# Which engine computes the lower halves of the feed-forward weights: VectorE and GpSimd in a fixed division, or VectorE alone

**Profiler page.** How to read it: one execution, slowest core, us unless ns; L and a number is a source line. 1 busy time by engine, 2 the same in 40 slices (tenths; PEclk the granted TensorE clock), 3 DMA queues, 4 the chain that set the end, 5 groups by cost and what they waited for, 6 DMA issues and landing times.

```text
span 716.1 us, 8005 instructions; the slowest of 8 cores (712.4 to 716.1 us)
## 1 busy us (share of the span) xinstructions
PE 638.7 (89%) x3013; PEld 413.7 (58%) x3013; DVE 634.8 (89%) x496; ACT 434.1 (61%) x373; POOL 526.3 (73%) x195
## 2 busy tenths in 40 slices
PE   1589988999999865889999999999999999899894
PEld 1576866878888433455555555555545555455562
DVE  6979679788889898989999999999996799899695
ACT  5624665566657545556767676666764666665662
POOL 3924154323227287659999999999998999999994
PEclk9779999999999987999999999999999999999998
DMA  8939659444378928649999999999998999999501
GB/s 241 332 87 332 217 121 335 168 184 173 124 258 289 349 91 281 247 176 330 329 334 350 344 334 334 337 345 342 332 337 304 329 336 338 347 346 329 201 1 33
DMA packets 31176, 190.05 MB, mean 265 GB/s; under 512 B 3705, under 2 KB 6497, under 8 KB 9049
## 3 DMA queue, kind: packets, MB, share of 16 engines
q1 hardware_dynamic: 30190, 188.49, 77.8%
q10 hardware_dynamic: 948, 1.04, 0.6%
HBM read 187.96 MB, written 1.80 MB: 265 GB/s over the span
## 4 chain that ended last, share of the span: by engine, by line
PE 47%; DVE 20%; POOL 19%; ACT 6%; issue 4%; DMA 2%; SPq 1%; ACTq 0%; DVEq 0%
PE ps L514 38%; POOL w_lo L958 18%; DVE w_lo L994 5%; PE ps L497 4%; DMA x_raw<-x_t 2%; PE ps L575 2%; DVE xp L1097 2%; DVE xc L1080 2%; ACT w_hi L753 1%; DVE conv_out L1084 1%; DVE xp L1104 1%; ACT L794 1%; DVE u_lo L1261 1%; DVE x_lo L1038 1%; SPq L423 1%
## 5 line engine op out<-in xcount | busy, mean ns | idle before, releaser
L958 POOL TENSOR_TENSOR w_lo<-w_raw,w_hi 128x768 fp32r<-128x768 f32 (+1 forms) x172 | 496.7, 2920 | 169.3 <-ACT w_hi L753 169.3
L994 DVE TENSOR_TENSOR w_lo<-w_raw,w_hi 128x1280 fp32r<-128x1280 f32 (+1 forms) x172 | 441.0, 2593 | 27.9 <-ACT w_hi L753 25.2
L753 ACT ACTIVATE w_hi<-w_raw 128x2048 fp32r<-128x2048 f32 x172 | 326.2, 1912 | 124.0 <-PE ps L514 108.3
L514 PE MATMUL ps<-w_hi,hid_lo 128*72 128x512 f32 x256 | 102.3, 399 | 0.0
L514 PE MATMUL ps<-w_hi,hid_hi 128*72 128x512 f32 x256 | 102.1, 399 | 0.0
L514 PE MATMUL ps<-w_hi,u_hi 128*72 128x512 f32 x256 | 101.3, 396 | 0.1
L514 PE MATMUL ps<-w_hi,u_lo 128*72 128x512 f32 x256 | 100.6, 393 | 0.0
L514 PE MATMUL ps<-w_lo,hid_hi 128*72 128x512 f32 x256 | 71.0, 399 | 8.7 <-POOL w_lo L958 5.3
L497 PE MATMUL ps<-x_hi,w_hi 128*128 128x268 f32 x256 | 57.5, 308 | 23.9 <-ACT w_hi L753 14.5
L514 PE MATMUL ps<-w_lo,u_hi 128*72 128x512 f32 x256 | 71.3, 400 | 5.0 <-DVE w_lo L994 0.7
L497 PEld LDWEIGHTS ps<-x_hi,w_hi 128*128 128x128 f32 x256 | 43.2, 202 | 25.9 <-ACT w_hi L753 14.5
(11 more groups left out here) (204 smaller groups left out, 650.8 us busy)
## 6 DMA issues: line engine op xcount, KB each, us to landing
w_raw<-weights SPq DMA_DIRECT2D x172, 1024.0 KB, 8.7
x_raw<-x_t SPq DMA_DIRECT2D x8, 536.0 KB, 13.0
gate_w<-w_gates ACTq DMA_DIRECT2D x6, 128.0 KB, 5.8
h<-x_own SPq DMA_DIRECT2D x1, 576.0 KB
gy_dram<-gy SPq DMA_DIRECT2D x1, 512.0 KB
bias_p<-gy_dram SPq DMA_DIRECT2D x8, 48.0 KB
y<-h SPq DMA_DIRECT2D x1, 324.0 KB
forced<-force SPq DMA_DIRECT2D x1, 269.5 KB, 19.6
```

The lines of the kernel that those rows point to most:

```text
L514: ins = nc.tensor.matmul(ps[0:t1 - t0, bank, :], x[:, k0 + j, t0:t1], w[:, j * CB:(j + 1) * CB], start=first and j == 0 and w is wh and x ...
L753: A(w_hi[s % HI_RING][:, :], w_raw[PLACE[s]][:, :], ACT.Copy).then_inc(hi_ready, 1)
L958: nc.gpsimd.tensor_tensor(w_lo[p][:, c:], w_raw[p][:, c:], w_hi[s % HI_RING][:, c:].bitcast(F32), ALU.subtract).then_inc(lo_pool, 1)
L994: v.tensor_tensor(w_lo[p][:, 0:c], w_raw[p][:, 0:c], w_hi[s % HI_RING][:, 0:c].bitcast(F32), ALU.subtract).then_inc(lo_ready, 1)
```

**Starting point.**

| what | before |
|---|---|
| median of 3 runs | 719.48 us |
| span of the profiled execution, slowest core (all cores) | 716.1 us (712.4 to 716.1) |
| the profiled execution's busy shares: PE, DVE, ACT, POOL | 89%, 89%, 61%, 73% |
| `w_lo` on POOL (L958), 172 instructions | 496.7 us busy |
| `w_lo` on DVE (L994), 172 instructions | 441.0 us busy |
| `w_hi` on ACT (L753), 172 instructions | 326.2 us busy |
| share of POOL's L958 in the chain that ended last | 18% |
| DMA over the span | 190.05 MB, 265 GB/s |

**Task.**

```python
h = h + mixed @ w_out[l]                                  # attention and recurrent group, each normed
hid = jnp.square(jax.nn.relu(rmsnorm(h, norm_mlp_g[l]) @ w_up[l]))     # 2048 -> 8192
h = h + hid @ w_down[l]                                   # 8192 -> 2048
y = rmsnorm(h, final_norm_g)
```

**Patch.** For slabs from `S_UP` on (slab 44, the first of `w_up`) `dve_cols` returns all 2048 columns, GpSimd's loop ends before them, and TensorE's wait on GpSimd's semaphore stays at the count of slab 43. Nothing changes for the slabs ahead.

```diff
+POOL_UNTIL = S_UP
...
 def dve_cols(s):
-    return SLAB - (POOL_BUSY if S_ATT + 4 <= s < S_REC else POOL_COLS)
+    return SLAB - (POOL_BUSY if S_ATT + 4 <= s < S_REC else POOL_COLS if s < POOL_UNTIL else 0)
+
+def pool_slabs(s):
+    return min(s, POOL_UNTIL - 1) + 1
...
         def low_ready(s):
             pe.wait_ge(lo_ready, s + 1)
-            pe.wait_ge(lo_pool, s + 1)
+            pe.wait_ge(lo_pool, pool_slabs(s))
...
-        for s in range(1, SLABS):
+        for s in range(1, POOL_UNTIL):
             low(s)
             if s == S_ATT:
                 group_sum(0)
```

**Forecast.** GpSimd was taken to set the pace at 3.07 us a slab, TensorE next at 2.77: 343.5 + 3.8 + 5.3 = 352.6 us instead of 377.4, 25 us less, perhaps 1 more. Forecast 693 us, range 687 to 703.

**Effect.** Run time went down by 4.6%.

The change makes the kernel faster: the ratio to the kernel before, run beside it, is 0.9537 with a 95% interval of 0.9511 to 0.9562. On 719.48 us that is 686.2 us, 33.3 us less.

A forecast was written before the change was run, and what follows sets the result against it.

The forecast's parts named there:

- Direction: Whole kernel: faster by over 0.3% with chance 0.94, within 0.3% 0.02, slower by over 0.3% 0.04.
- mechanism: From slab 44 on: GpSimd sets the pace at 3.07 us; it and VectorE seem to take turns at the same memory.
- the sum: End of slab 47 to 707.43 us: 352.6 us instead of 377.4, removing 25 us; first up slabs perhaps 1 more.
- Price of VectorE's 2048 columns: From slab 44 on, without GpSimd: at most 1.48 x 2048 / 1280 = 2.37 us.
- the other work of the up part: Evacuation and split of hidden values, 0.73 and 0.45 us per four slabs, bring VectorE to 2.66 us a slab.
- The count of slabs: From the end of slab 47 to 707.43 us: 124 slabs took 377.4 us and should take 124 x 2.77 = 343.5.
- the forecast's own prices: After slab 47: 2.77 us a slab, 3.8 us for transposes, about 5.3 for spreading the final gain and the slow slab.
- The first slabs: First slabs of the up part: perhaps 1 us more saved.
- The loads: DMA at share 0.99, 3.08 us a slab; 35 us lead should just cover 2.77, else a few us return.
- The way to slower: Loads, not GpSimd, stretch VectorE: 4.6 us a slab, about 915 us; chance 0.04 of slower by over 0.3%.

**Why the prediction was wrong in size, and right in its cause.**

The forecast was 693 us in a range of 687 to 703; measured were 686.2 us, 33.3 us faster against the 26.5 us forecast. Direction and mechanism held; the sum was 7 us short and the range too narrow by 0.8 us.

**The main cause.** In the feed-forward part GpSimd's and VectorE's subtractions (`w_lo = w_raw - w_hi`), each with two inputs in SBUF, held each other up, and the pair took 3.07 us per slab of weights (128 x 2048, one of 128 in that part) while TensorE needs only 2.77. Without GpSimd's share VectorE does all 2048 columns in 2.29 us and TensorE sets the pace: 48 matmuls in 11.11 us. The runs show it from both sides. With GpSimd subtracting unrelated data beside the changed kernel, VectorE's instruction grew to 3.60 us and the kernel took 808.78 us. With VectorE's share cut to 128 columns in the kernel before, GpSimd's same 768 columns fell from 3.10 to 1.96 us and the time to about 690 us. That it is GpSimd's reading, and not its writing, follows by elimination from a third run: with a fill of 1.39 us per slab on GpSimd beside the changed kernel, VectorE stayed at 2.29 us and the time at 688.64 us. The Trainium skill, page "SBUF — State Buffer", section "Who interferes with whom", states that a VectorE instruction with two SBUF inputs contends with a GpSimd instruction that reads SBUF and not with one that only writes it. The traces agree: 3.60 us for VectorE's instruction beside GpSimd's subtraction, 2.29 us beside its fill.

**Price of VectorE's 2048 columns.** Forecast: at most 2.37 us, scaled from its shortest 1280 columns. Measured: 2.29 us. With the other work of the up part that stayed below TensorE's time, as forecast: VectorE was busy for 35.9 of 40 us there.

**The count of slabs: the step that failed.** The forecast took the stretch from the first transposes of hidden values to the last matmul as 124 slabs. The transposes of a group of four up slabs come two slabs after its last one, so 122 were left: the trace before has 488 matmuls with `w_lo` behind the first transposes, four a slab. Their cost by the forecast's own prices is 122 x 2.77 + 3.8 + 5.3 = 347.0 us instead of 352.6, a gain of 30.4 instead of 25 us. On core 0 the stretch from the end of these transposes went from 704.57 - 325.49 = 379.1 us to 670.49 - 321.51 = 349.0 us: 30.1 less; on cores 1, 2, 3, 6 and 7 it was 27.4 to 31.2 less. The old pace was 377.4 / 122 = 3.09 us a slab; dividing by 124 gave 3.04, below the 3.07 us that the trace showed between slabs, and that was the sign that the count was off.

**The first slabs.** Forecast: perhaps 1 us. The first six slabs of the up part, from their first matmul with `u_lo` to the first transposes, went from 325.0 - 305.3 = 19.7 us to 321.1 - 304.3 = 16.8 us, which is 2.9 us less; on the same five other cores it was 1.7 to 3.0 less. Before, TensorE's weight loads waited there (305 to 326 us) 1.8 us for the lower halves and 2.7 us for other results of VectorE and ScalarE; after, 0.4 us. On core 0 the two stretches and 1.0 us ahead of slab 44, which the forecast did not have, make the 34.0 us by which its span fell. So the miss of 7 us is in the main the 5.6 us of the slab count; the rest is of small terms, which differ from core to core.

**The loads.** Forecast: their lead of about 35 us should just cover the faster pace, and a few us return if not. They did run out: from 621 us on ScalarE waited for a load before nearly every slab, 14 times and 16.8 us in all, and landing times grew from a median of 8.7 us and a longest of 10.2 us to 22.0 and 34.2 us. The cost at the end was small, at most about 349.0 - 347.0 = 2 us by difference. That the bound is real was shown by leaving out a third of the feed-forward matmuls: 687.49 us, no gain. The Trainium skill, page "DMA: Bandwidth & Descriptors", section "Specifications", states an HBM limit of about 358 GB/s per core. The traces show 332 to 344 GB/s at a DMA share of 1.00; no run here tells where in the path of the loads that limit sits.

**The way to slower** (VectorE's long times come from the loads, 915 us) is refuted: VectorE needs 2.29 us for 2048 columns beside loads at a DMA share of 1.00, and 3.60 us beside a share of 0.73 when GpSimd subtracts too.

**What to carry to other kernels.**

When two engines share an elementwise job and both run back to back, take the shortest instance of each as its own price and compare the sum with the pair's period. If they come near, as 1.48 + 1.83 = 3.31 us against a period of 3.07 us here, the division buys almost no parallel work, and the engine with fewer us per column should have all of it. Before multiplying a saving by a count, divide the old stretch by that count and see that it gives the period in the timeline. A queue of loads that is full but not yet waited for is the next limit: here it took only some 30 us of gain to reach it.

**What the runs showed of the hardware that was not expected.**

- The two subtractions do not exclude each other for their whole length. VectorE's 2048 columns take 2.29 us without GpSimd and GpSimd's shortest 768 took 1.83 us, together 4.12; the pair took 3.84 us from one start to the next. With 1280 columns on VectorE it is 1.48 + 1.83 = 3.31 us, and the pair took 3.07. So 0.24 to 0.28 us of each pair overlaps; by the 1.96 us that GpSimd's instruction took beside VectorE's 128 columns, which may have held it up a little, it would be some 0.4 us. The Trainium skill, page "SBUF — State Buffer", section "SBUF: two separate sides", says that whichever of two such instructions starts first gets the port pair that the engines share for the whole instruction and that the other fully blocks. By that the periods would be at least the sums; both are shorter, and the measurement decides.
- When TensorE needs the weights faster, the load rate does not move: 335 to 342 GB/s in the windows of the kernel before between 340 and 500 us, 332 to 344 after, 333 to 339 with a third of the matmuls left out. Only the landing time grows, from a median of 8.7 us to 22.0 and 32.7 us. The issue of one load on the queue's engine took 0.33 us in the median before and after the change, and 2.57 us in the run with a third of the matmuls left out.
